# A hybrid decoder layer on eight cores: which engine issues the attention loads, and who orders the bias tables

## The diff under test

Pair loads move from ScalarE to GpSimd, head loads from ScalarE to SyncE. Stage 1 writes the values a second time, into `vf_d`, laid out by residues, with 128 further DMAs, and a pair's residue values are then two DMAs instead of sixteen. All four raw table loads are issued beside short heads 2, 3, 6 and 7. The bias tables (`tn`) are ordered by VectorE instead of GpSimd, for each head of a pair, with part of them copied from the ordered part. The rotary tables (`tab`) come after the first four row tiles, with a buffer for each of the two angles.

```diff
     for fn in rows(0):
         fn()
         O.turn()
+    O.add("tab")
...
-for _k, _tile in enumerate([("b", 0, 0), ("b", 0, 0), ("b", 1, 0), ("b", 2, 0), ("b", 2, 0), ("b", 3, 0), ("b", 4, 0)]):
+for _k, _tile in enumerate([("b", 1, 0), ("b", 1, 0), ("b", 2, 0), ("b", 2, 0), ("b", 3, 0), ("b", 3, 0), ("b", 4, 0)]):
     bring(_tile, ("lp", 0, _k))
-for _k, _tile in enumerate([("b", 4, 0), ("b", 5, 0), ("b", 6, 0), ("b", 6, 0), ("b", 7, 0), ("f", 0, 0), ("f", 0, 2)]):
+for _k, _tile in enumerate([("b", 5, 0), ("b", 5, 0), ("b", 6, 0), ("b", 6, 0), ("b", 7, 0), ("f", 0, 0), ("f", 0, 2)]):
     bring(_tile, ("lp", 1, _k))
...
-    bring(("f", _p - 1, 0), ("lt", _p))
-bring(("b", 0, 0), ("lt", 0))
-bring(("b", 5, 0), ("lt", 1))
...
+for _k, _tile in enumerate([("b", 2, 0), ("b", 3, 0), ("b", 6, 0), ("b", 7, 0)]):
+    bring(_tile, ("lt", _k))
+for _k in range(2):
+    bring(("b", 4, 0), ("tn", 0, _k))
+    bring(("b", 6, 0), ("tn", 1, _k))
+    bring(("f", 1, 1 + 2 * _k), ("tn", 2, _k))
+    bring(("f", 2, 1 + 2 * _k), ("tn", 3, _k))
...
         def act_a(q, e):
-                if t[0] == "lb":
-                    load = t[1]
-                    q.wait_ge(pv_done, head_end[load - 4 if load < 8 else load - 2] + 1)
-                    load_head(q, e, load)
-                elif t[0] == "lp":
-                    _, pair, piece = t
-                    stage_1_over(q)
-                    if pair >= 2:
-                        q.wait_ge(pv_done, pair_end[pair - 2] + 1)
-                    load_piece(q, e, pair, piece)
...
             for n, shift in enumerate((0.0, PI / 2)):
-                q.wait_ge(trig_done, n)
+                rr = rrs[n]
...
+                elif k == "tn":
...
+                    for half in range(2):
+                        f0 = r3(P["fr3"][:, hd, 256 * half:256 + 128 * half], 16)[:, :, 0:8]
+                        e.tensor_copy(out=r3(P["TF4"][:, half, hd, 64 * half:128], 8), in_=f0)
+                    near = P["nr3"][:, hd, :].rearrange("p (d a r) -> p d r a", a=8, r=16)
+                    T = P["TT3"][:, hd, :]
...
+                    for slot, d0, n in ((0, 0, 3), (7, 1, 2)):
+                        e.tensor_copy(out=T[:, slot * 128:(slot + n) * 128].rearrange("p (d r a) -> p d r a", r=16, a=8),
+                                      in_=near[:, d0:d0 + 2 * n - 1:2]).then_inc(tn_tmp, 1)
+                    e.memset(T[:, 768:896], 0.0)
+                    q.wait_ge(tn_tmp, n0 + 2)
+                    e.tensor_copy(out=T[:, 384:768], in_=T[:, 0:384])
+                    e.tensor_copy(out=T[:, 1408:1536], in_=T[:, 896:1024])
+                    e.tensor_copy(out=T[:, 1152:1408], in_=T[:, 896:1152]).then_inc(tn_done, 1)
...
         def gp_tables(q, e, pair, part):
...
-                for hd in range(2):
-                    near = P["nr3"][:, hd, :].rearrange("p (d a r) -> p d r a", a=8, r=16)
-                    for slot, d0, n in ((0, 0, 3), (3, 0, 3), (7, 1, 2), (9, 1, 2), (11, 1, 1)):
...
         def gp_a(q, e):
+                elif t[0] == "lp":
...
+                    load_piece(q, e, pair, piece)
...
-                for a in range(8):
-                    src = bass.AP(va_d.tensor, ((pair * 128 + a) * 32 + 16 * half) * 130, [[130, 16], [8 * 32 * 130, 16], [1, 130]])
-                    e.dma_start(out=P["VF"][a:128:8, half, :, :], in_=src).then_inc(la_in[i], 16)
+                e.dma_start(out=P["VF"][:, half].rearrange("p r d -> p (r d)"),
+                            in_=vf_d[pair][128 * half:128 * half + 128, :]).then_inc(la_in[i], 16)
...
+                    for pair in range(4):
+                        dst = bass.AP(vf_d.tensor, (pair * 32 + 4 * s + j) * 128 * 130, [[130, 16], [16 * 130, 8], [1, 130]])
+                        e.dma_start(out=dst, in_=VaS[s % 2][:, pair, j, :]).then_inc(va_out[s % 2], 16)
...
         def sp_a(q, e):
+                if k == "lb":
+                    load = t[1]
+                    q.wait_ge(pv_done, head_end[load - 4 if load < 8 else load - 2] + 1)
+                    load_head(q, e, load)
```

More of the change, by code:

```diff
@@ L385 @@
 bring(("b", 15, 1), ("lx",))
-for _k in range(3):
+for _k, _tile in enumerate([("b", 2, 0), ("b", 3, 0), ("b", 6, 0), ("b", 7, 0)]):
[5 more added lines that the diff above has]
+    bring(("f", 2, 1 + 2 * _k), ("tn", 3, _k))
     bring(("b", 5 + _k, 0), ("tp", 0, _k))
@@ L453, in build_program @@
     va_d = scratch("va_d", [4, 128, 32, 130])
+    vf_d = scratch("vf_d", [4, 32 * 8, 16 * 130])
     kb_d = scratch("kb_d", [4, 128, S])
@@ L513, in build_program @@
         lk_in = [sem(f"lk_in{i}") for i in range(2)]
-        tp_done = sem("tp_done")
+        tp_done, tn_tmp, tn_done = sem("tp_done"), sem("tn_tmp"), sem("tn_done")
         s_full, e_done, ma_done, mb_done, pv_done = sem("s_full"), sem("e_done"), sem("ma_done"), sem("mb_done"), sem("pv_done")
@@ L594, in build_program @@
         st.top = trig_at
-        ang, nf, rr, tt_ = st.f32(512), st.f32(512), st.f32(512), st.f32(512)
+        ang, nf, tt_ = st.f32(512), st.f32(512), st.f32(512)
+        rrs = [st.f32(512) for _ in range(2)]
         posi = tt_.bitcast(I32)
@@ L815, in pe_a @@
                         else:
-                            q.wait_ge(la_in[load % 2], 16 * 17 * (load // 2 + 1))
+                            q.wait_ge(la_in[load % 2], 48 * (load // 2 + 1))
                         if kind == "f":
-                            q.wait_ge(tp_done, 3 * load + 2)
+                            q.wait_ge(tp_done, 2 * load + 2)
                     pair_ready(q, ready)
@@ L931, in act_p @@
         def act_p(q, e):
[L932 to L936, removed]
             for t in plan_p:
                 k = t[0]
-                if k == "tt" and t[2] == 1:
+                if k == "tab":
+                    for n, dst in enumerate((sin_tm, cos_tm)):
+                        q.wait_ge(prep, prep_end[n])
+                        e.activation(out=dst, in_=rrs[n], func=AF.Sin).then_inc(trig_done, 1)
+                    q.wait_ge(rb_in, 16)
+                    e.activation(out=relb, in_=relb, func=AF.Exp).then_inc(rb_exp, 1)
+                elif k == "tt" and t[2] == 1:
                     _, h, n, b, u = t
@@ L1039, in act_a @@
             for t in plan_a:
-                if t[0] == "lb":
-                    load = t[1]
-                    q.wait_ge(pv_done, head_end[load - 4 if load < 8 else load - 2] + 1)
-                    load_head(q, e, load)
-                elif t[0] == "lp":
-                    _, pair, piece = t
-                    stage_1_over(q)
-                    if pair >= 2:
-                        q.wait_ge(pv_done, pair_end[pair - 2] + 1)
-                    load_piece(q, e, pair, piece)
-                elif t[0] == "E":
+                if t[0] == "E":
                     _, kind, g, h, unit, p = t
@@ L1120, in dve_trig, with dve_tables @@
                 done(e.tensor_scalar(out=rr, in0=rr, scalar1=-PI, scalar2=PI, op0=ALU.max, op1=ALU.min))
-        def dve_p(q, e):
-            e.memset(ones1, 1.0).then_inc(con_ms, 1)
-            dve_trig(q, e)
+        def dve_tables(q, e):
             q.wait_ge(trig_done, 2)
@@ L1143, in dve_p @@
             q.wait_ge(tab_done, 23)
+        def dve_p(q, e):
+            e.memset(ones1, 1.0).then_inc(con_ms, 1)
+            dve_trig(q, e)
             for t in plan_p:
                 k = t[0]
-                if k == "tt" and t[2] != 1:
+                if k == "tab":
+                    dve_tables(q, e)
+                elif k == "tt" and t[2] != 1:
                     _, h, n, b, u = t
@@ L1173, in dve_p @@
                     if s >= 2:
-                        q.wait_ge(va_out[s % 2], 16 * (s // 2))
+                        q.wait_ge(va_out[s % 2], VA_OUT * (s // 2))
                     dst = VaS[s % 2][:, :, j, :].rearrange("p a (h d) -> p a h d", d=65)[:, :, :, 0:64]
@@ L1249, in dve_a @@
                     q.wait_ge(e_done, g + 1)
-                    q.wait_ge(tp_done, 3 * load + (3 if kind == "n" else 2))
+                    q.wait_ge(tn_done, 2 * load + 2)
                     if kind == "n":
@@ L1262, in dve_a @@
                         e.tensor_tensor(out=pv, in0=pv, in1=tv, op=ALU.mult).then_inc(ma_done, 1)
+                elif k == "tn":
+                    _, pair, hd = t
+                    P = PA[pair % 2]
+                    if pair >= 2:
+                        q.wait_ge(ma_done, pair_ma[pair - 2])
+                    else:
+                        stage_1_over(q)
+                    q.wait_ge(lt_in[pair % 2], LT_NEED * (pair // 2 + 1))
+                    for half in range(2):
[3 more added lines that the diff above has]
+                    T = P["TT3"][:, hd, :]
+                    n0 = 2 * (2 * pair + hd)
+                    for slot, d0, n in ((0, 0, 3), (7, 1, 2)):
[6 more added lines that the diff above has]
+                    e.tensor_copy(out=T[:, 1152:1408], in_=T[:, 896:1152]).then_inc(tn_done, 1)
                 elif k == "mb":
```

(40 more changed lines are left out.)

## The computation

```python
xn = rms_norm(h, norm_mix_g)
qa, ka, va, c_q, c_kv, k_rope = split(xn @ w_in)
# group A, 8 heads: three dilated windows (128,1), (512,4), (2048,16), QK-norm, T5 bias;
# the branches are weighted by their softmax denominators
out_a = dilated_attention(rms_norm(qa), rms_norm(ka), va, rel_bias)
# group B, 8 heads: low-rank latents, up-projections, shared rotary key, dense causal softmax
qb = rms_norm(c_q) @ w_uq
k_nope, vb = split(rms_norm(c_kv) @ w_ukv)
out_b = causal_block_attention(rope(qb), rope(concat(k_nope, k_rope)), vb)
h = h + concat(out_a, out_b) @ w_o
h = h + square(relu(rms_norm(h) @ w_ff1)) @ w_ff2
```

## The kernel as it stood

| | us |
|---|---|
| median of three runs | 1488.88 |
| profiled execution | 1488.93 |
| its span on the slowest core | 1487.4 |
| 475 to 585 (short heads): PE, VectorE, ScalarE, GpSimd busy | 79.81, 29.40, 74.95, 26.33 of 110 |
| 600 to 722 (pairs): the same | 81.08, 83.63, 69.74, 93.75 of 122 |
| 825 to 972 (long heads): the same | 137.97, 25.90, 140.46, 19.55 of 147 |
| granted TensorE clock in these three stretches | 0.77, 0.77, 0.99 |
| ScalarE's idle time put down to "issue" at the exponentials L1065 and L1056, 425 to 972 | 35.9 and 18.7 |
| share of the DMA engines busy, 0 to 80 and 80 to 435 | all of it, and 0.39 |

### Its profile

One profiled execution on the slowest core, in us unless ns is written; L12 is line 12 of the kernel. 1 busy time (PEld: TensorE's weight loads), 2 busy tenths in 40 slices (PEclk: granted clock), 3 DMA queues, 4 the chain that ended last, 5 costly groups with the idle time before them and its releaser, 6 DMA issues.

```text
span 1487.4 us, 23006 instructions; the slowest of 8 cores (1478.2 to 1487.4 us)
## 1 busy us (share of the span) xinstructions
PE 1268.0 (85%) x6975; PEld 605.3 (41%) x7064; DVE 562.1 (38%) x938; ACT 737.6 (50%) x1357; POOL 334.1 (22%) x344
## 2 busy tenths in 40 slices
PE   0988888879876677677588999998999999999998
PEld 0444444444432234344333333344444444444444
DVE  5554545555541124777521111156321321321420
ACT  2555566565545576666579999943310310310310
POOL 4152151241500125877330010033100000000000
PEclk9999999989997686878799999999999999999999
DMA  9936435423237452444458555459912001001001
GB/s 178 199 77 148 110 78 128 119 80 73 51 95 165 104 125 64 100 118 93 105 81 148 108 105 119 128 182 252 182 30 71 29 26 61 28 29 69 17 29 57
DMA packets 110359, 147.31 MB, mean 99 GB/s; under 512 B 39040, under 2 KB 83072, under 8 KB 109472
## 3 DMA queue, kind: packets, MB, share of 16 engines
q1 hardware_dynamic: 60096, 89.41, 21.9%
q0 software_dynamic: 25248, 26.06, 12.4%
q10 hardware_dynamic: 24896, 30.37, 8.3%
HBM read 130.03 MB, written 41.70 MB: 115 GB/s over the span
## 4 chain that ended last, share of the span: by engine, by line
PE 68%; ACT 9%; issue 6%; POOL 5%; DVE 4%; DMA 3%; SPq 3%; ACTq 2%; DVEq 0%; POOLq 0%
PE pp L915 15%; PE pp L925 15%; PE pp L842 9%; PE pp L877 8%; PE pp L709 4%; PE pp L896 4%; PE pp L695 4%; ACT arena L1065 3%; PE pp L717 3%; POOL arena L1450 3%; PE pp L781 2%; PE pp L684 1%; SPq L1547 1%; POOL arena L1428 1%; PE pp L676 1%
## 5 line engine op out<-in xcount | busy, mean ns | idle before, releaser
L1065 ACT ACTIVATE arena<-pp,arena 128x1024 bf16<-128x1024 f32 (+7 forms) x384 | 297.2, 916 | 69.6 <-issue 35.9
L842 PE MATMUL pp<-arena 96*128 96x512 bf16 (+3 forms) x640 | 192.0, 368 | 50.3 <-ACT arena L1065 39.2
L1091 ACT ACTIVATE arena<-pp 128x512 f32<-128x512 f32 x128 | 76.4, 597 | 315.9 <-PE pp L915 314.2
L915 PE MATMUL pp<-arena 128*128 128x512 bf16 x1003 | 222.8, 382 | 1.1
L925 PE MATMUL pp<-arena 128*128 128x512 bf16 x1004 | 220.6, 379 | 1.1
L877 PE MATMUL pp<-arena 128*65 128x512 bf16 (+3 forms) x640 | 194.4, 374 | 14.9 <-DVE arena L1283 13.6
L1428 POOL TENSOR_TENSOR arena<-arena 64x512 bf16<-64x512 f32 x64 | 87.8, 1371 | 353.7 <-DMA arena<-rd_d 346.9
L915 PEld LDWEIGHTS pp<-arena 128*128 128x128 bf16 x1024 | 100.7, 98 | 122.3 <-issue 3.0
L925 PEld LDWEIGHTS pp<-arena 128*128 128x128 bf16 x1024 | 100.2, 98 | 120.8
L1332 DVE TENSOR_TENSOR arena<-arena 128x512 bf16<-128x512 f32 x128 | 88.6, 692 | 137.1 <-ACT arena L1091 137.1
L1268 DVE TENSOR_TENSOR arena<-arena 128x128 bf16<-128x128 bf16 x128 | 44.6, 350 | 207.5 <-ACT arena L1065 207.4
(11 more groups left out here) (143 smaller groups left out, 1473.3 us busy)
## 6 DMA issues: line engine op xcount, KB each, us to landing
arena<-xr SPq DMA_DIRECT2D x48, 512.0 KB, 6.4
arena<-w_ff POOLq DMA_DIRECT2D x16, 1024.0 KB, 15.9
arena<-rd_d SPq DMA_DIRECT2D x32, 256.0 KB, 3.7
h_d<-arena SPq DMA_DIRECT2D x16, 512.0 KB, 8.8
arena<-h_d SPq DMA_DIRECT2D x16, 512.0 KB, 3.4
out<-arena SPq DMA_DIRECT2D x16, 512.0 KB, 2.7
va_d<-arena SPq DMA_DIRECT2D x8, 520.0 KB, 6.9
vb_d<-arena SPq DMA_DIRECT2D x8, 520.0 KB, 8.0
```

What stands on the lines that cost most here:

```text
L842: mm = e.matmul(pairs[p][:, lo * 128:hi * 128], lhsT=P["K"][:, n * 128:(n + 1) * 128], rhs=P["Q"][:, lo * 128:hi * 128], start=True, stop= ...
L915: mm = e.matmul(ps[b], lhsT=W13[:, kk, f * 128:(f + 1) * 128], rhs=hnT4[:, c, kk, :], start=(kk == 0), stop=(kk == 7))
L1065: e.activation(out=pf[:, i0 * 128:1024], in_=pairs[p][:, i0 * 128:1024], func=AF.Exp, scale=rkB3[:, n, h:h + 1]).then_inc(e_done, 1)
L1091: e.activation(out=rl[n % 2], in_=ps[b], func=AF.Relu).then_inc(free[b], 1)
```

## Forecast, written ahead of the run

No single engine was taken to bound the program, so gains were added by stage: 8 + 11 + 16 + 18 + 3 - 6 - 2 = 48 us, giving 1441 us, with 1415 to 1464 in 8 of 10 cases.

## Measured

The kernel now needs 1.3% less time.

The kernel after takes 1467.98 us, the median of five runs (1465.44 to 1474.48), against 1488.88 us (median of five here too). Two of the five runs of the kernel before fell in a slower state of the chip (1593.06 and 1605.56 us), so the ratio takes the fast runs alone: 0.9872, with a 95% interval of 0.9838 to 0.9907. By the medians that is 20.9 us faster, by the ratio 19 us, or 1.3%. It lies 27 us above the forecast of 1441 us and 4 us above its range, and in the class "within 2%", to which the prediction gave 0.12.

The account below looks back on a forecast made before the run.

Parts of the forecast that it names:

- 11 + 16 us: Attention opening: ScalarE no longer behind its first pair load, 11 us; short heads: ScalarE's issues gone, 16 of about 23 us.
- the long heads 3: Long heads: ScalarE loses 2 us of issues a head, mostly hidden; gain 3 us.
- The 6 us for SyncE: Two consecutive short heads: SyncE falls behind with table issues, denominators' copies come late, VectorE waits; 6 us taken back.
- Gain: 8 us: Start: rotary tables come behind the first four row tiles, so rows can move some 9 us earlier; gain 8 us.
- weights may land late: Start: a caveat beside the 8 us gain from moving rows before the rotary tables; no size given.
- 2 us back: Stage 1: the residue copy adds 128 issues and many 260-byte writes, for which there is room; 2 us taken back.
- Gain: 18 us: Pairs: the chain through GpSimd's near tables, SyncE's table issues and ScalarE's 5.34 us of issues is relieved; gain 18 us.
- an estimate of 4: Pairs: the smaller table work VectorE takes over from GpSimd, estimated at 4 us a pair.
- a way to about 1470 us: SyncE's backlog stalls VectorE and PE in most short heads, GpSimd's loads delay its folding; only two early gains remain.
- the two early gains: Gains at the start (8 us, rows earlier) and the attention's start (11 us, ScalarE's wait for its first pair load).

## Review

### Why the prediction was wrong in size

**The measured outcome and its main cause.** The kernel went from 1488.88 to 1467.98 us. By stages, short heads gained 19.6 us, pairs 7.8 and long heads 3.3, together 30.7; 9.5 us were given back before the first score. The main cause is that ScalarE, which computes all exponentials in the attention, no longer issues the loads: with ScalarE issuing them again, and everything else changed, the kernel took 1491.88 us (ratio 1.0004), and the attention 16.3 us longer, 11.3 of them in the short heads, 3.8 in the long heads and 1.2 in the pairs. That this is the time of the kernel before is a coincidence of sums: that kernel also carries the cost of the second copy, and gains of the other parts cover it. The other 14 us of the attention's gain, 8.3 in the short heads and 6.6 in the pairs less 0.5 in the long heads, belong to the fewer and later loads and to the bias tables, fetched at other places and ordered by VectorE, which no run takes apart. ScalarE's idle time at its own issues shows the same two parts: 52 us in the kernel before, 25.3 with the loads back on it, 0.3 in the kernel after.

**Right in sum: the short and the long heads.** The prediction gave the opening of the attention and the short heads 11 + 16 us, took 6 back because SyncE would fall behind with its issues, and gave the long heads 3. Measured: 19.6 and 3.3. The stall behind the first pair load was the largest piece: with the loads back on ScalarE it returned as one wait of 14.52 us. It was 10.84 us on the same core in the kernel before; the second copy lengthens it, to 17.28 us where the copy was added alone. The 6 us for SyncE are not confirmed by themselves. Late denominators are in the trace there, a copy of 10.93 us and a store of 6.66 us on the chain of core 1 at 477 and 488 us, but no run isolates their price, and only the sum fits.

**Wrong: "Gain: 8 us" at the start.** The step took the time at which rows can move as the time that counts. PE did start 12.5 us earlier (27.1 against 39.6), but on core 1 it then waited 11.1 us for the query weights. Even in the kernel before they had landed just in time, at 82.4 us on that core with their first use at 82.88; in the kernel after they landed at 88.3. After that wait PE ran at 1.2 GHz, half its clock, for some 4 us. Two things had to come together to delay the weights: from its issue the last of them took 74.5 us to land in the kernel after (median over the cores), but 69.8 with the tables put back before the rows, 70.8 without the copy, 68.0 with the copy alone on the kernel before and 68.0 in that kernel itself. With the earlier start the first store of the copy is issued at 66.7 us, with the copy alone at 73.0. And even where the weights were not delayed, the earlier start gained nothing, since PE reached them earlier and waited (7.3 us without the copy). With the tables put back before the rows the kernel took 1464.68 us, no more than with them moved. With the copy absent as well, moving them made no difference (ratios 0.9803 and 0.9805). The prediction said "weights may land late" and then left it out of the sum. The DMA engines were full to 80 us in the table that it rested on; that row said that an earlier start had nothing to be fed with.

**Wrong: the second copy as "2 us back".** Added alone to the kernel before, it cost 10 to 11 us (1500.05 us, ratio 1.0068); in the changed kernel it cost 6 by the medians. Stage 1 has nearly the room for it that the prediction claimed (it ended 1.2 us later with the copy alone), but what comes right behind has not. The first heads' loads are issued behind the copy's stores and share the DMA engines with them (fully busy on core 1 from 450 to 460 us), and the gap before the first score rose from 5.7 to 9.7 us in both kernels; and whatever waits for the end of stage 1 waits longer, which cost the short heads 5.2 us where ScalarE still did. As many stores with an eighth of the data cost only 2 us, so most of it goes with the data, though those stores were also shorter to issue. Its size shows in the DMA engines' share from 80 to 435 us, here before and after (us, busy PE, PEld, DVE, ACT, POOL, clock, DMA share, GB/s):

```profile
80.00:435.00 355.00, 302.93 (x1903) 156.45 (x1901) 180.76 (x290) 205.21 (x560) 112.54 (x146) 0.97 0.37 93
```

```profile
80.00:435.00 355.00, 295.00 (x1835) 151.85 (x1835) 173.34 (x277) 198.67 (x547) 110.77 (x145) 0.94 0.58 102
```

The share rose by 0.21 for 9 GB/s more: the copy's bytes were only 4.26 MB, and they took more than half as much DMA time as all other traffic of the stage. The Trainium skill, "DMA: Bandwidth & Descriptors", section Specifications, puts the least transfer for line rate at 512 B and says that below it the engine reads, modifies and writes. The trace agrees with the direction, with the shares 0.37 and 0.58 for runs of 260 bytes; whether a read and a write back happen no run here shows.

**Wrong: the pairs, "Gain: 18 us", measured 7.8.** The step read the chain as if GpSimd's tables, SyncE's table issues and ScalarE's own issues were all that held the pairs. There was another wait beside them: VectorE stood still for the denominators, 32.9 us in the kernel before. SyncE brings them with a copy that it issues in order, behind the previous tile's round trip through DRAM. The prediction knew this wait, but counted it only in the short heads. Taking it out alone gave 6.5 us of the pairs, the change alone 7.8, and both together 22.8 (176.7 to 153.9 us), more than the 14.3 of the two added: each hid part of the other. What VectorE took over was sized rightly, 4.3 us a pair against an estimate of 4, and leaving it out for two pairs gave only 2.4 us. With the reciprocals placed later the changed kernel took 1455.60 us.

**The sum.** Start and copy 15.5 us worse than forecast (a gain of 6 against a loss of 9.5), pairs 10.2, the heads together 1.1 and the rest 0.4: 27 us. The prediction also named a way to about 1470 us, and the result lies 2 us from it, but by luck: that way kept the two early gains and lost those of the heads, and what happened is nearly the reverse, a loss before the attention and the gain in the heads.

**What stays open.** The end of stage 1 varies between runs of kernels whose stage 1 is alike: 442.6 to 448.9 us in four kernels with copy and early tables, and 438.2 to 441.4 in those that lack one or both. It goes with the weights: the last of them landed 73 to 79 us after its issue in the four and 68 to 72 in the others. So the delay belongs to the two together; how the copy's stores delay a load that was issued some 55 us before them is not shown. Of the 23.9 us that the loads on ScalarE cost, 5 lie in stage 1, where the weights landed 4.6 us later than in the kernel after, and are not explained by the issuer. What SyncE's further issues cost the short heads, and what the tables' move to VectorE gave the pairs, no run shows.

### What to carry to other kernels

An engine that paces a stage should issue no DMA there, above all none that waits for the end of the stage before: such a wait stands in front of every later instruction of that engine (14.52 us here). An earlier start was worth nothing here while the DMA engines were full, so ask first when the last weight lands. And before pricing the removal of one wait in a chain, look at what each in-order engine waits for next: the late denominators removed alone gave 6.5 us, the issues and tables 7.8, both 22.8.

### What the runs showed of the hardware

- Stores of 260-byte runs raised the DMA engines' busy share from 0.37 to 0.58 while the rate rose from 93 to 102 GB/s; with an eighth of them it was 0.38 and 93 GB/s.
- A wait of 10.87 us on PE was followed by matmuls at half speed (3.57 us for eight, against 1.73, at a granted clock of 0.50), so this wait for data cost more than its length.
- Of the 32 stores of 4 KB to DRAM (`rd_d`) on core 1 half took at most 1.4 us from issue to landing in the kernel before and 1.8 in the kernel after, but single ones took 8.2 and 9.2 us. On the chain of the kernel after they appear with 4.83 and 6.86 us.
- One issue of a 128-partition store with 260-byte runs held SyncE's queue for 583 ns (median), one with 16 partitions 417 ns.
